# The last of four Strassen groups: its splitting and copying work on ScalarE and VectorE in another order

### What is the reference?

```python
def first_block(x, ...):
    ...
        h = _rms_norm(x, norm_ffn_pre[i])
        f = jnp.square(jax.nn.relu(h @ w_ffn_up[i])) @ w_ffn_down[i]
        x = x + _rms_norm(f, norm_ffn_post[i])
    return x

def second_block(x, ...):
    ...
        h = rms_norm(x, norm_mlp[l])
        x = x + jnp.square(jax.nn.relu(h @ w_up[l])) @ w_down[l]
    return rms_norm(x, norm_final)
```

### Which lines change?

In the last up group (u = 3) of a quarter, the list of steps of its own is dropped and the group follows the order of the groups before it. On ScalarE the two relus of group 2 now come after both halves of the w_down split, and the two squares of group 2 after the last copy out of PSUM. On VectorE the second half of the w_down split comes right after the second addition, and the two low squares of group 2 come after the third addition. Nothing is added or taken away. This happens six times in the kernel: q = 1, 2, 3 in each of the two FFNs.

Order of the steps in group 3, ScalarE before: copied 0, positive(2,0), positive(2,1), down_upper 0, copied 1, square_high(2,0), square_high(2,1), down_upper 1, copied 2. After: copied 0, down_upper 0, copied 1, down_upper 1, positive(2,0), positive(2,1), copied 2, square_high(2,0), square_high(2,1).

VectorE before: added 0, down_lower 0, added 1, square_low(2,0), square_low(2,1), down_lower 1, added 2, added 3. After: added 0, down_lower 0, added 1, down_lower 1, added 2, square_low(2,0), square_low(2,1), added 3.

```diff
@@ ScalarE, up(b, q, u)
                 copied(b, q, u, 0)
-                if u == 3:
-                    positive(b, q, 2, 0)
-                    positive(b, q, 2, 1)
-                    down_upper(group(b, q, 4), 0)
-                    copied(b, q, u, 1)
-                    square_high(2, 0)
-                    square_high(2, 1)
-                    down_upper(group(b, q, 4), 1)
-                    copied(b, q, u, 2)
-                    return
                 if u == 0:
                     upper_sum(b, q, u, SUM4)
                     upper_a22(b, q, u + 1)
-                upper_a(b, q, u + 1)
+                if u < 3:
+                    upper_a(b, q, u + 1)
+                else:
+                    down_upper(group(b, q, 4), 0)
                 copied(b, q, u, 1)
-                upper_sum(b, q, u + 1, SUM2)
+                if u < 3:
+                    upper_sum(b, q, u + 1, SUM2)
+                if u == 3:
+                    down_upper(group(b, q, 4), 1)
                 if u:
                     positive(b, q, u - 1, 0)
-                upper_sum(b, q, u + 1, SUM1)
+                if u < 3:
+                    upper_sum(b, q, u + 1, SUM1)
                 if u:
                     positive(b, q, u - 1, 1)
                 copied(b, q, u, 2)
                 if u:
                     square_high(u - 1, 0)
-                upper_sum(b, q, u + 1, SUM3)
-                upper_sum(b, q, u + 1, SUM4)
+                if u < 3:
+                    upper_sum(b, q, u + 1, SUM3)
+                    upper_sum(b, q, u + 1, SUM4)
                 if u:
                     square_high(u - 1, 1)
@@ VectorE, up(b, q, u)
                 added(b, q, u, 0)
-                if u == 3:
-                    down_lower(b, q, 0)
-                    added(b, q, u, 1)
-                    square_low(b, q, 2, 0)
-                    square_low(b, q, 2, 1)
-                    down_lower(b, q, 1)
-                    added(b, q, u, 2)
-                    added(b, q, u, 3)
-                    return
                 if u == 0:
                     lower_block(b, q, u + 1, A22)
-                lower_block(b, q, u + 1, A11)
-                lower_block(b, q, u + 1, SUM2)
+                if u < 3:
+                    lower_block(b, q, u + 1, A11)
+                    lower_block(b, q, u + 1, SUM2)
+                else:
+                    down_lower(b, q, 0)
                 added(b, q, u, 1)
-                lower_block(b, q, u + 1, SUM1)
+                if u == 3:
+                    down_lower(b, q, 1)
+                if u < 3:
+                    lower_block(b, q, u + 1, SUM1)
                 added(b, q, u, 2)
-                lower_block(b, q, u + 1, SUM3)
+                if u < 3:
+                    lower_block(b, q, u + 1, SUM3)
                 if u:
                     square_low(b, q, u - 1, 0)
+                if u == 3:
+                    square_low(b, q, u - 1, 1)
                 added(b, q, u, 3)
-                lower_block(b, q, u + 1, SUM4)
-                if u:
-                    square_low(b, q, u - 1, 1)
+                if u < 3:
+                    lower_block(b, q, u + 1, SUM4)
+                    if u:
+                        square_low(b, q, u - 1, 1)
```

### What does the profiler show before the change?

The page is one execution under the profiler, slowest core; times in us unless marked ns, Lnnn a source line. Parts: engine busy times, 40 slices in busy tenths (PEclk is TensorE's granted clock), DMA queues, the critical chain, the costliest instruction groups (busy, mean ns, idle before and its releaser), DMA issues.

```text
span 1314.6 us, 26559 instructions
## 1 busy us (share of the span) xinstructions
PE 1255.1 (95%) x11253; PEld 1153.1 (88%) x11253; DVE 760.0 (58%) x1024; ACT 581.1 (44%) x1020; POOL 398.1 (30%) x312
## 2 busy tenths in 40 slices
PE   7999989999889999999999979999999999999997
PEld 7677887888789899999999978676788999999997
DVE  5478725554437626739557457434466385583763
ACT  5446425445234525526346333545444164371552
POOL 7023226223000525336234205000033352452520
PEclk8999989999889999999999989999999999999999
DMA  6223200000252232324333323211223233233331
GB/s 207 65 64 99 93 1 2 3 3 3 65 193 65 97 97 68 126 65 128 99 97 106 120 68 102 65 62 36 81 65 125 68 97 129 73 122 97 97 113 65
DMA packets 102073, 109.40 MB, mean 83 GB/s; under 512 B 1970, under 2 KB 97252, under 8 KB 101956
## 3 DMA queue, kind: packets, MB, share of 16 engines
q1 hardware_dynamic: 101876, 107.45, 26.1%
q0 software_dynamic: 80, 0.26, 0.1%
HBM read 105.60 MB, written 2.10 MB: 82 GB/s over the span
## 4 chain that ended last, share of the span: by engine, by line
PE 82%; DVE 8%; ACT 4%; issue 3%; DVEq 1%; POOL 0%; ACTq 0%; DMA 0%; POOLq 0%
PE ps L528 10%; PE ps L530 10%; PE ps L529 10%; PE ps L617 6%; PE ps L618 6%; PE ps L619 6%; PE ps L493 4%; PE ps L495 4%; PE ps L494 4%; DVE w_lo L1782 2%; PE ps L579 1%; PE ps L581 1%; PE ps L580 1%; PE ps L802 1%; ACT w_hi L1198 1%
## 5 line engine op out<-in xcount | busy, mean ns | idle before, releaser
L528 PE MATMUL ps<-w_hi,a_hi 128*128 128x256 f32 x1024 | 286.1, 279 | 0.0
L529 PE MATMUL ps<-w_lo,a_hi 128*128 128x256 f32 x1024 | 285.9, 279 | 0.0
L530 PE MATMUL ps<-w_hi,a_lo 128*128 128x256 f32 x1024 | 285.8, 279 | 0.0
L1782 DVE TENSOR_TENSOR w_lo<-w_raw,w_hi 128x2048 fp32r<-128x2048 f32 (+1 forms) x63 | 149.5, 2373 | 88.8 <-ACT w_hi L1198 85.7
L528 PEld LDWEIGHTS ps<-w_hi,a_hi 128*128 128x128 f32 x1024 | 192.5, 188 | 0.1
L529 PEld LDWEIGHTS ps<-w_lo,a_hi 128*128 128x128 f32 x1024 | 192.5, 188 | 0.1
L530 PEld LDWEIGHTS ps<-w_hi,a_lo 128*128 128x128 f32 x1024 | 192.5, 188 | 0.0
L1198 ACT ACTIVATE w_hi<-w_raw 128x2048 fp32r<-128x2048 f32 (+1 forms) x60 | 113.9, 1899 | 132.2 <-PE ps L530 108.3
L2634 POOL TENSOR_TENSOR hsq<-tmp 128x512 f32<-128x512 f32 x64 | 95.6, 1509 | 89.9 <-ACT tmp L1305 61.4
L617 PE MATMUL ps<-th,w_hi 128*128 128x256 f32 x384 | 108.2, 282 | 1.1 <-ACT tmp L1291 1.1
L1872 DVE TENSOR_TENSOR w_lo<-w_raw,w_hi 128x1024 fp32r<-128x1024 f32 (+1 forms) x72 | 93.3, 1309 | 26.0 <-ACT w_hi L1266 25.8
(11 more groups left out here) (369 smaller groups left out, 3095.7 us busy)
## 6 DMA issues: line engine op xcount, KB each, us to landing
w_raw<-w_ffn_up_dram SPq DMA_DIRECT2D x16, 1024.0 KB, 5.7
w_raw<-w_ffn_down_dram SPq DMA_DIRECT2D x16, 1024.0 KB, 5.2
w_raw<-w_up_dram SPq DMA_DIRECT2D x16, 1024.0 KB, 5.6
w_raw<-w_down_dram SPq DMA_DIRECT2D x16, 1024.0 KB, 5.2
w_raw<-w_in_first_dram SPq DMA_DIRECT2D x12, 1024.0 KB, 5.4
w_raw<-w_out_dram SPq DMA_DIRECT2D x8, 1024.0 KB, 5.2
xn<-x_dram SPq DMA_DIRECT2D x8, 512.0 KB, 6.7
w_raw<-w_in_dram SPq DMA_DIRECT2D x4, 1024.0 KB, 5.4
```

What stands on the lines that cost most here:

```text
L528: mm(o, hi[:, hb + k, tok], whi, start=first and own and k == ks[0], stop=False, skip_group_check=True)
L529: mm(o, hi[:, hb + k, tok], wlo, start=False, stop=False, skip_group_check=True)
L530: m = mm(o, lo[:, hb + k, tok], whi, start=False, stop=last and k == ks[-1], skip_group_check=True)
L1782: v.tensor_tensor(w_lo[:, g % 2, :, 0:n], w_raw[:, g % 2, :, 0:n], w_hi[:, g % 2, :, 0:n].bitcast(F32), ALU.subtract).then_inc(sm["w_lo_re ...
```

### How long did it take before?

| | before |
|---|---|
| time, median of three runs | 1314.25 us (1311.1 to 1316.36) |
| the profiled execution's own time | 1316.36 us |
| its span | 1314.6 us |
| mean granted TensorE clock | 0.983 of full speed |
| PE busy | 1255.1 us, 95% |
| DVE busy | 760.0 us, 58% |
| ACT busy | 581.1 us, 44% |
| POOL busy | 398.1 us, 30% |
| chain that ended last | PE 82%, DVE 8%, ACT 4%, issue 3% |

### Faster or slower?

Run time went up by 0.65%.

| | before | after |
|---|---|---|
| time, median of eight runs | 1316.46 us (1311.1 to 1317.85) | 1324.79 us (1320.59 to 1326.82) |
| ratio | | 1.0065, 95% interval 1.0046 to 1.0084 |
| the profiled execution's own time | 1316.36 us | 1320.14 us |
| its span | 1314.6 us | 1318.4 us |
| mean granted TensorE clock | 0.983 | 0.992 |

Eight runs put the kernel before at 1316.46 us, so the difference of the medians is 8.3 us, and the ratio is worth 8.6 us. The two profiled executions lie only 3.8 us apart: the one of after had a higher granted clock, 0.992 against 0.983, and the difference in clock lies ahead of the first FFN quarter with seven products. So the change is read from the stretch that it touches, not from the two spans.

What follows compares the result with a forecast made beforehand. The prediction took TensorE to bound the kernel where the change acts. Six times 1.15 us at the starts of the down phases is 6.9 us, so 1321 us, with a range of 1316.5 to 1325.

Steps and rivals of the forecast that it cites:

- TensorE is the bound and has no slack here: Group 3's last block product to first down matmul, 0.11 us apart: nothing to gain, a late operand paid in full.
- When the relus start: ScalarE, group 3: group 2's relus stand behind the second w_down copy and start at about 540.5, against 536.18 before.
- The last copy out of PSUM: End of group 3 on ScalarE: slips by about 0.5 us, still ahead of the A22 product that needs it.
- The chain from relu to low square: ScalarE, GpSimd, VectorE before each down phase: 3.9 us plus some 0.3 us of crossing; TensorE stands still 0.9 to 1.4 us.
- The sum of 6.9 us: All six down phases together: six times a TensorE delay of 1.15 us, giving 1321 us.
- The strongest way to no slowdown: Group 3: GpSimd's squares meet a quiet VectorE, low squares end near 544.0, bubbles 0.5 us each: 3 us, 1317 us.
- the time of need: Start of the down phase: its first matmul, at 543.48, needs the w_down split's second half and group 2's low squares.

### Why the change made the kernel slower, and what the prediction had of it

**Main cause.** TensorE starts each of the six down phases 1.48 us later, since the low squares of group 2 come late, and they are late because ScalarE's two relus, the first link of the chain relu, square, low square, stand behind a w_down copy that itself waits for the SUM1 product. In the trace, the last matmul of the up phase and the first of the down phase are 1.59 us apart after and 0.11 us before, and within 0.01 us the same at all six places. Six times 1.48 us is 8.9 us; the measured ratio of 1.0065 (1.0046 to 1.0084) is worth 8.6 us. With only the two relus put back in front of the copy, the kernel took 1315.3 us against 1314.41 us before (ratio 1.0012, 0.9994 to 1.0031). With the new order kept but the first matmuls of the down phase made independent of those squares, it took 1311.52 us (ratio 0.9986, 0.9967 to 1.0005).

**TensorE is the bound and has no slack here: right.** The prediction read from two matmuls 0.11 us apart that an earlier operand gains nothing and a late one is paid in full. The second half of the w_down split did come earlier, and nobody used it. The delay was not won back: from the end of the up phase of one quarter to that of the next it took 86.11 us after (539.22 to 625.33) and 85.16 us before (543.68 to 628.84). The stretch of before holds a short wait of TensorE for a copy out of PSUM, and the next one, without it, took 84.58 us (628.84 to 713.42), 1.53 us less than after.

**When the relus start: right.** The prediction put them behind the second w_down copy: "second addition seen at 539.42, plus 1.05 us for the copy" gave 540.5. It was 540.46 in the clock of the trace before (4.46 us added to the times of after, so that both traces have the copy of the A22 product at 543.68), where the kernel before had them at 536.18. The last copy out of PSUM slipped by 0.45 us (541.29 against 540.84), as the prediction said, and TensorE did not wait for it.

**The chain from relu to low square: the mis-sized term.** The prediction took 3.9 us for it from group 3's undisturbed squares, added some 0.3 us for VectorE's work crossing GpSimd's, and put the delay at 1.15 us, the middle of 0.9 to 1.4. This is the step that failed: measured were 4.39 us (536.00 to 540.39) and 0.11 us more until the matmul ran, so the delay was 1.48 us, above the whole span of 0.9 to 1.4. The sum of 6.9 us fell 2.0 us short of the 8.9 us that the trace counts. The time of 1324.79 us stands at the very edge of the range of 1316.5 to 1325 us (1316.46 us times the ratio of 1.0065 is 1325.0), 3.6 us above the prediction's sum of 1314.25 + 6.9 us. Of these, 2.2 us are not the change's: three runs had put the kernel before at 1314.25 us, eight put it at 1316.46. The other 1.4 us are the delay's. Two things were short in it. The first square on GpSimd ran against the subtraction of the second w_down half (536.12 to 537.35) and took 1.56 us and not 1.04; this is the view of one line's instructions in the changed kernel (ns min/median/max), first GpSimd's, then VectorE's:

```profile
L2633 POOL TENSOR_TENSOR hsq<-tmp x1: 1557/1557/1557, 536.7 to 536.7; 128x512 f32<-128x512 f32 x1
...
L1911 DVE TENSOR_TENSOR a_lo<-hsq,a_hi x1: 1443/1443/1443, 538.4 to 538.4; 128x512 fp32r<-128x512 f32 x1
```

and in the kernel that had only ScalarE's new order, where no subtraction ran at that time:

```profile
L2632 POOL TENSOR_TENSOR hsq<-tmp x2: 1040/1040/1040, 536.5 to 537.5; 128x512 f32<-128x512 f32 x2
```

That is 0.5 us, not 0.3. With only ScalarE's new order the low squares ended 0.64 us after the copy of the A22 product began (539.69 against 539.05), in the changed kernel 1.17 us (540.39 against 539.22): the same 0.5 us. The prediction charged the third addition with a part of its 0.3 us. It costs the squares nothing that the traces show: in the kernel with the two relus put back, an addition of 0.42 us ran wholly inside the first square, and the two squares took 2.04 us, as undisturbed ones do:

```profile
534.42 0.42 DVE L1904 TENSOR_TENSOR tmp<-tmp,ps 128x256 f32<-128x256 f32 x1 [0.46 <-PE ps L619]
...
533.98 2.04 POOL L2633 TENSOR_TENSOR hsq<-tmp 128x512 f32<-128x512 f32 x2 [6.36 <-ACT tmp L1305]
```

The second thing is the 0.11 us from the end of the last low square to the matmul, which the sum left out, as it took the end of the operand for the start of the matmul.

The Trainium skill, SBUF — State Buffer, section "SBUF: two separate sides", says that a VectorE instruction with two inputs in SBUF and a GpSimd instruction that reads SBUF take turns at one pair of ports, the later one waiting until the other has ended. The trace agrees to within 0.14 us. The first square, begun at 536.69, would by this end 1.04 us after the subtraction (537.35) and last 1.70 us, and it took 1.56 us. The first low square, begun at 538.35, would end 0.68 us after the second square (539.25) and last 1.58 us, and it took 1.44 us, against 0.68 us alone.

**VectorE's part.** The prediction didn't weigh the two engines' halves of the change apart. With VectorE's new order alone the kernel took 1317.32 us against 1314.41 us (ratio 1.0025, 1.0007 to 1.0043), with TensorE 0.19 us late at the down phases. With ScalarE's alone it took 1332.66 us (ratio 1.0157, 1.0129 to 1.0186), more than both together, with TensorE 2.04 us late: given late relus, VectorE's new order helps, since the subtraction that TensorE needs no longer stands behind the late low squares.

**The strongest way to no slowdown** was a quiet VectorE that lets the squares end early, with delays of 0.5 us. It did not happen: the new order puts VectorE's subtraction right on the first square. Nor would it have been so cheap: with ScalarE's new order alone the squares did meet a quiet VectorE, and the low squares ended at 544.32 in the clock of the trace before (0.64 us after the copy at 543.68), not near 544.0, and 0.84 us after the time of need.

### What carries over to other kernels?

In an engine's program order, look for work that stands behind a wait it doesn't need: here two relus that ran 4.3 us earlier in the kernel before stood behind a copy that first waited 1.10 us for TensorE, and they fitted into that wait. The head of a chain over three engines belongs in front; its last link decides when the bounding engine goes on, and work that nobody waits for can fill the idle time behind it. Before believing that a piece of work done earlier helps, check which of the operands of the next matmul comes last; and where the order must stay, ask whether TensorE can begin with operands that are already there.

### What did the runs show of the hardware that was not expected?

A pause of TensorE can cost more than its length. With ScalarE's new order alone TensorE was idle for 1.87 us ahead of a down phase, and then its granted clock was 0.83 on average over the 4 us around it, with matmuls 0.21 us apart in place of 0.12:

```profile
541.34 0.28 PE L528 MATMUL ps<-w_hi,a_hi 128*128 128x256 f32 x1
541.46 0.28 PE L529 MATMUL ps<-w_lo,a_hi 128*128 128x256 f32 x1
541.57 0.35 PE L530 MATMUL ps<-w_hi,a_lo 128*128 128x256 f32 x1
541.72 0.42 PE L528 MATMUL ps<-w_hi,a_hi 128*128 128x256 f32 x1
541.93 0.41 PE L529 MATMUL ps<-w_lo,a_hi 128*128 128x256 f32 x1
```

It went from the level of 2.4 GHz to that of 1.2 GHz some 0.8 us after work had begun again, and each such fall cost about 1.6 us: from the last copy out of PSUM in one quarter's up phase to that in the next it took 88.26 us with a fall and 86.70 us without one. In the profiled execution three of six pauses brought one; in the changed kernel's, six pauses of 1.3 us brought none. The Trainium skill, TensorE: Matmul & The Clock Gate, section "What's actually happening", says that the gate knows these two levels, and sets them by how busy TensorE has been recently. The trace agrees on the levels, with matmuls 0.12 us apart right behind the pause and 0.21 us apart from 541.72 on. Why three of six equal pauses brought a fall and three did not is open.
